# Experts' products in float32r halves, with rounding on ScalarE and subtraction on VectorE

## The diff under test

Each float32 operand of the stage's products is split into a high half, rounded to float32r (ScalarE for weights and tokens, VectorE for the activations), and a low half, the rest, subtracted by VectorE and also float32r. Each product becomes three: high x high, high x low, low x high. Gate and up now stand side by side in one tile, so that one product has 512 columns. The loads have three buffers for blocks instead of four, refilled once the halves are made; the halves have two. The number of blocks goes from 64 to 63, which is the most that the padding can need. GpSimd still writes all descriptors, in another order: the down weights of n + 3, then tokens, gate and up of n + 4.

```diff
@@ constants @@
-NBLK = 2 * S // P + NE
+NBLK = 2 * S // P + NE - 1
@@ stage_experts, tiles @@
-    NB = 4
+    NB, TURN = 3, 6
+    REST = NBLK % TURN + TURN
...
-        wg = st.sb("wg", [P, NB, KD * DE])
-        wu = st.sb("wu", [P, NB, KD * DE])
-        wd = st.sb("wd", [P, NB, KE * D])
-        xT = st.sb("xT", [P, 2, KD, P])
+        w = st.sb("w", [P, NB, 3, KD * DE])
+        wh = st.sb("wh", [P, 2, 3, KD * DE], F32R)
+        wl = st.sb("wl", [P, 2, 3, KD * DE], F32R)
+        xh = st.sb("xh", [P, KD, P], F32R)
+        xl = st.sb("xl", [P, KD, P], F32R)
...
@@ GpSimd @@
-                        pool.wait_ge(y_done, n - (NB - 1))
+                        pool.wait_ge(t_done, n - NB + 1)
+                        pool.wait_ge(gul_v, 4 * (n - NB) + 4)
...
+                def load_d(n, b, c, first=False):
+                    if not first:
+                        pool.wait_ge(dl_ready, 2 * (n - NB) + 2)
+                    nc.gpsimd.tensor_tensor(none[:, 2:3], none[:, 0:1], none[:, 0:1], ALU.add)
+                    pool.indirect_dma_start(w[:, b, 2], None, views["wd"],
+                                            bass.IndirectOffsetOnAxis(ix[:, c, 1:2], 0)).then_inc(wd_loaded[b], 16)
...
@@ TensorE @@
-                    for q, w in enumerate((wg, wu)):
-                        for kd in range(KD):
-                            mm = nc.tensor.matmul(psG[k][:, q], xT[:, k, kd], w[:, b, kd * DE:(kd + 1) * DE],
-                                                  start=(kd == 0), stop=(kd == KD - 1))
+                    for kd in range(KD):
+                        cols = slice(kd * DE, (kd + 1) * DE)
+                        high, low = wh[:, k, 0:2, cols], wl[:, k, 0:2, cols]
+                        nc.tensor.matmul(psG[k][:], xh[:, kd], high, start=(kd == 0), stop=False)
+                        nc.tensor.matmul(psG[k][:], xh[:, kd], low, start=False, stop=False)
+                        mm = nc.tensor.matmul(psG[k][:], xl[:, kd], high, start=False, stop=(kd == KD - 1))
...
                     for half in range(2):
+                        out = psY[:, half * 512:(half + 1) * 512]
                         for j in range(KE):
-                            mm = nc.tensor.matmul(psY[:, half * 512:(half + 1) * 512], aT[:, j],
-                                                  wd[:, b, j * D + half * 512:j * D + (half + 1) * 512],
-                                                  start=(j == 0), stop=(j == KE - 1))
+                            cols = slice(j * D + half * 512, j * D + (half + 1) * 512)
+                            nc.tensor.matmul(out, ah[:, j], wh[:, k, 2, cols], start=(j == 0), stop=False)
+                            nc.tensor.matmul(out, ah[:, j], wl[:, k, 2, cols], start=False, stop=False)
+                            mm = nc.tensor.matmul(out, al[:, j], wh[:, k, 2, cols], start=False, stop=(j == KE - 1))
@@ ScalarE: high halves @@
+                    for i in range(4):
+                        q, cols = piece(i)
+                        nc.scalar.copy(wh[:, k, q, cols], w[:, b, q, cols]).then_inc(guh_ready, 1)
...
+                    for i in range(2):
+                        cols = piece(i)[1]
+                        nc.scalar.copy(wh[:, k, 2, cols], w[:, b, 2, cols]).then_inc(dh_ready, 1)
...
-                    nc.scalar.copy(xT[:, k, KD // 2:KD], psT[:, KD // 2:KD]).then_inc(xT_a, 1)
+                    nc.scalar.copy(xh[:], psT[:]).then_inc(xh_ready, 1)
...
+                    if left > 2:
+                        high_gu(n + 2, (r + 2) % NB, r % 2, 2 * i + (r + 2) // NB + 1)
+                    if left > 1:
+                        exps(n + 1, (r + 1) % 2)
+                    if left > 2:
+                        turned(n + 2)
+                    if left > 1:
+                        high_d(n + 1, (r + 1) % NB, (r + 1) % 2, 2 * i + (r + 1) // NB + 1)
+                    back(n, r % 2, 3 * i + r // 2 + 1)
@@ VectorE: low halves @@
+                    for i in range(4):
+                        q, cols = piece(i)
+                        dve.wait_ge(guh_ready, 4 * n + i + 1)
+                        nc.vector.tensor_tensor(wl[:, k, q, cols], w[:, b, q, cols], wh[:, k, q, cols], ALU.subtract).then_inc(gul_v, 1)
...
-                    nc.vector.tensor_copy(xT[:, k, 0:KD // 2], psT[:, 0:KD // 2]).then_inc(xT_v, 1)
+                    dve.wait_ge(xh_ready, n + 1)
+                    nc.vector.tensor_tensor(xl[:], psT[:], xh[:], ALU.subtract).then_inc(xl_ready, 1)
...
-                    nc.vector.tensor_copy(aT[:], psA[:]).then_inc(aT_ready, 1)
+                    nc.vector.tensor_copy(ah[:], psA[:]).then_inc(ah_ready, 1)
+                    dve.wait_ge(ah_ready, n + 1)
+                    nc.vector.tensor_tensor(al[:], psA[:], ah[:], ALU.subtract).then_inc(aT_ready, 1)
...
                     a_turned(n)
+                    if left > 2:
+                        low_gu(n + 2, (r + 2) % NB, r % 2)
+                    if left > 1:
+                        gated(n + 1, (r + 1) % 2)
+                    if left > 2:
+                        turned(n + 2)
+                    if left > 1:
+                        low_d(n + 1, (r + 1) % NB, (r + 1) % 2)
+                    evacuate(n, r % 2, 3 * i + r // 2 + 1)
```

More of the change, by code:

```diff
@@ L2887, in stage_experts @@
         rt = st.sb("rt", [P, NBLK], I32)
-        none = st.sb("none", [P, 2], I32)
+        none = st.sb("none", [P, 3], I32)
         wi = st.sb("wi", [P, NBLK], I32)
-        ix = st.sb("ix", [P, NB, 2], I32)
+        ix = st.sb("ix", [P, TURN, 2], I32)
         x = st.sb("x", [P, NB, D])
-        wg = st.sb("wg", [P, NB, KD * DE])
-        wu = st.sb("wu", [P, NB, KD * DE])
-        wd = st.sb("wd", [P, NB, KE * D])
-        xT = st.sb("xT", [P, 2, KD, P])
+        w = st.sb("w", [P, NB, 3, KD * DE])
[3 more added lines that the diff above has]
+        xl = st.sb("xl", [P, KD, P], F32R)
         se = st.sb("se", [P, DE])
@@ L2898, in stage_experts @@
         a = st.sb("a", [P, DE])
-        aT = st.sb("aT", [P, KE, P])
+        ah = st.sb("ah", [P, KE, P], F32R)
+        al = st.sb("al", [P, KE, P], F32R)
         y = st.sb("y", [P, 2, D])
@@ L2911, in stage_experts @@
         t_done = st.sem("t_done")
-        xT_a = st.sem("xT_a")
-        xT_v = st.sem("xT_v")
+        xh_ready = st.sem("xh_ready")
+        xl_ready = st.sem("xl_ready")
+        guh_ready = st.sem("guh_ready")
+        gul_v = st.sem("gul_v")
+        dh_ready = st.sem("dh_ready")
+        dl_ready = st.sem("dl_ready")
+        ah_ready = st.sem("ah_ready")
         g_done = st.sem("g_done")
@@ L2929, in stage_experts, with piece @@
         }
+        PIECE = KD * DE // 2
+        def piece(i):
+            return i // 2, slice(i % 2 * PIECE, (i % 2 + 1) * PIECE)
         with nc.Block() as block:
@@ L2936, in _, with load_gu @@
                 pool.wait_ge(c_loaded, 48)
-                def load(n, k, free):
-                    if free:
-                        pool.wait_ge(y_done, n - (NB - 1))
-                    nc.gpsimd.tensor_tensor(ix[:, k, 0:1], rt[:, bass.ds(n, 1)], none[:, 0:1], ALU.add)
-                    nc.gpsimd.tensor_tensor(ix[:, k, 1:2], wi[:, bass.ds(n, 1)], none[:, 0:1], ALU.add).then_inc(ix_ready, 1)
+                def load_gu(n, b, c, first=False):
+                    if not first:
+                        pool.wait_ge(t_done, n - NB + 1)
+                        pool.wait_ge(gul_v, 4 * (n - NB) + 4)
+                    nc.gpsimd.tensor_tensor(ix[:, c, 0:1], rt[:, bass.ds(n, 1)], none[:, 0:1], ALU.add)
+                    nc.gpsimd.tensor_tensor(ix[:, c, 1:2], wi[:, bass.ds(n, 1)], none[:, 0:1], ALU.add).then_inc(ix_ready, 1)
@@ L2944, in load @@
                     pool.wait_ge(ix_ready, n + 1)
                     nc.gpsimd.tensor_tensor(none[:, 1:2], none[:, 0:1], none[:, 0:1], ALU.add)
[L2946 to L2949, removed]
@@ L2950, in load @@
-                    pool.indirect_dma_start(wu[:, k], None, views["wu"], weights).then_inc(gu_loaded[k], 16)
-                    pool.indirect_dma_start(wd[:, k], None, views["wd"], weights).then_inc(wd_loaded[k], 16)
-                for k in range(NB):
[L2954 to L2957, removed]
+                    weights = bass.IndirectOffsetOnAxis(ix[:, c, 1:2], 0)
@@ new lines, in load_gu @@
+                    pool.indirect_dma_start(x[:, b], None, d["hf"], bass.IndirectOffsetOnAxis(ix[:, c, 0:1], 0)).then_inc(x_loaded[b], 16)
+                    pool.indirect_dma_start(w[:, b, 0], None, views["wg"], weights).then_inc(gu_loaded[b], 16)
+                    pool.indirect_dma_start(w[:, b, 1], None, views["wu"], weights).then_inc(gu_loaded[b], 16)
+                def load_d(n, b, c, first=False):
+                    if not first:
+                        pool.wait_ge(dl_ready, 2 * (n - NB) + 2)
+                    nc.gpsimd.tensor_tensor(none[:, 2:3], none[:, 0:1], none[:, 0:1], ALU.add)
+                    pool.indirect_dma_start(w[:, b, 2], None, views["wd"],
```

(152 more changed lines are left out.)

## The program it belongs to

```python
x_rows = x_pad[row_tok].reshape(nb, MOE_BLK, D)        # MOE_BLK 128, D 1024

def expert(args):
    xb, e = args                                       # w_g, w_u: 1024 x 256, w_d: 256 x 1024
    return (jax.nn.silu(xb @ w_g[e]) * (xb @ w_u[e])) @ w_d[e]

y = lax.map(expert, (x_rows, block_e)).reshape(P, D)
out = jnp.zeros((T + 1, D)).at[row_tok].add(y * row_w[:, None])[:T]
```

## Baseline

| what | value |
|---|---|
| time, median of 3 runs | 5048.78 us (5032.15 to 5055.06) |
| the profiled execution | 5055.27 us, span 5053.7 us |
| busy over the span: PE, PEld, DVE, ACT, POOL | 82%, 60%, 51%, 36%, 19% |
| bytes moved | 592.50 MB, mean 117 GB/s |
| experts' stage, slices 32 to 37 of 40 (126 us each) | PE 9 tenths, DVE 2, ACT 1, POOL 3 to 4, DMA 9, 363 to 368 GB/s |

### One profiled run, no edit

How to read it: one execution, slowest core, us unless ns; L and a number is a source line. 1 busy time by engine, 2 the same in 40 slices (tenths; PEclk the granted TensorE clock), 3 DMA queues, 4 the chain that set the end, 5 groups by cost and what they waited for, 6 DMA issues and landing times. The chain is left out here.

```text
span 5053.7 us, 57785 instructions
## 1 busy us (share of the span) xinstructions
PE 4147.5 (82%) x18773; PEld 3013.3 (60%) x18773; DVE 2586.0 (51%) x3834; ACT 1810.5 (36%) x3472; POOL 952.2 (19%) x984
## 2 busy tenths in 40 slices
PE   6999887899997959976452878878886599999588
PEld 5887343566665848854001666656666477777466
DVE  4655888666664320123895777776325122222355
ACT  2221000788885222223100555555211111111355
POOL 0000300000000200000000565554000433333110
PEclk9999898999998979988555889889885799999799
DMA  3121501111112531124302323221441699999432
GB/s 119 61 66 54 140 29 43 25 25 25 25 25 102 173 106 60 60 81 110 88 13 53 76 57 83 67 53 44 177 145 50 253 367 363 368 366 365 158 124 92
DMA packets 246337, 592.50 MB, mean 117 GB/s; under 512 B 65347, under 2 KB 126857, under 8 KB 217277
## 3 DMA queue, kind: packets, MB, share of 16 engines
q1 hardware_dynamic: 194665, 312.95, 19.7%
q0 software_dynamic: 51552, 278.03, 15.7%
HBM read 463.95 MB, written 132.19 MB: 118 GB/s over the span
## 5 line engine op out<-in xcount | busy, mean ns | idle before, releaser
L1016 DVE TENSOR_TENSOR C_el<-C_e,C_eh 128x512 fp32r<-128x512 f32 (+1 forms) x544 | 373.5, 691 | 225.8 <-ACT C_eh L1048 224.6
L2284 DVE TENSOR_TENSOR F_el<-F_e,F_eh 128x512 fp32r<-128x512 f32 (+1 forms) x320 | 341.5, 1076 | 127.2 <-ACT F_eh L2423 121.0
L1047 ACT ACTIVATE C_e<-C_psS 128x512 f32<-128x512 f32 (+1 forms) x544 | 325.8, 599 | 118.5 <-PE C_psS L1067 82.9
L1048 ACT ACTIVATE C_eh<-C_psS 128x512 fp32r<-128x512 f32 (+1 forms) x544 | 321.3, 591 | 0.0
L656 DVE TENSOR_REDUCE B_mx<-B_ps 128x1 f32<-128x1024 f32 x256 | 297.3, 1216 | 27.9 <-PE B_ps L746 26.4
L3086 DVE COPY X_xT<-X_psT 128x512 f32<-128x512 f32 x64 | 44.2, 691 | 488.1 <-PE X_psT L2984 488.1
L337 PE MATMUL A_psG<-A_wh,A_uh 128*128 128x512 f32 (+1 forms) x656 | 251.9, 384 | 23.1 <-DVE A_wl L397 7.9
L846 PE MATMUL M_ps<-M_kb,M_qb 96*128 96x512 bf16 (+2 forms) x320 | 147.2, 555 | 148.7 <-DVE M_mx L872 78.8
L2422 ACT ACTIVATE F_e<-F_psS 128x512 f32<-128x512 f32 (+1 forms) x320 | 172.8, 540 | 222.8 <-PE F_psS L2542 199.7
L1066 PE MATMUL C_psS<-C_qs,C_kh 128*128 128x512 f32 (+1 forms) x544 | 219.1, 403 | 40.8 <-DVE C_qs L995 40.8
L338 PE MATMUL A_psG<-A_wl,A_uh 128*128 128x512 f32 (+1 forms) x656 | 248.5, 379 | 0.0
(11 more groups left out here) (500 smaller groups left out, 9712.6 us busy)
## 6 DMA issues: line engine op xcount, KB each, us to landing
y<-X_y SPq DMA_DIRECT2D x64, 512.0 KB, 4.7
F_xs<-xm SPq DMA_DIRECT2D x64, 256.0 KB, 3.4
A_late<-in_w_in SPq DMA_DIRECT2D x8, 1152.0 KB, 5.1
A_x<-in_x SPq DMA_DIRECT2D x16, 512.0 KB, 4.6
gates<-A_late SPq DMA_DIRECT2D x16, 512.0 KB, 2.7
C_qq<-hT POOLq DMA_DIRECT2D x32, 256.0 KB, 4.4
O_mixed<-attn SPq DMA_DIRECT2D x32, 256.0 KB, 3.9
O_gt<-gates SPq DMA_DIRECT2D x16, 512.0 KB, 4.6
```

Source lines behind the costliest of these rows:

```text
L1016: nc.vector.tensor_tensor(el[0:rows, slot], e[0:rows, slot], eh[0:rows, slot], ALU.subtract).then_inc(el_done, 1)
L1047: nc.scalar.activation(e[0:rows, slot], psS[slot][0:rows], ACT.Exp)
L1048: nc.scalar.activation(eh[0:rows, slot], psS[slot][0:rows], ACT.Exp).then_inc(e_done, 1)
L2284: nc.vector.tensor_tensor(el[:, slot, 0:width], e[:, slot, 0:width], eh[:, slot, 0:width], ALU.subtract).then_inc(el_done, 1)
```

## Timing with the edit

Run time went down by 1.5%.

The changed kernel takes 4967.07 us (median of 4 runs, 4959.98 to 4970.72) against 5045.25 us before (4 runs, 5032.15 to 5055.06). The ratio is 0.9845, interval 0.9819 to 0.9871: 78 us faster, outside the range that was given. The profiled executions, spans 4964.7 and 5053.7 us, differ by 89 us; the one of before lies at the upper end of its runs.

The account below looks back on a forecast made before the run. It took DMA (11.0 us a block) and VectorE (10.9) as bounds, 11.1 with friction: a gain of 34 us, less about 8 for the start and 6 for clock and buffers, net -20, giving 5028 us, 8 in 10 between 4995 and 5110.

Parts of the forecast that it names:

- TensorE's new time: Experts' stage: 36 float32r products and ten transposes need 8.4 + 1.1 = 9.5 us a block on TensorE.
- VectorE as the engine that takes over: Experts' stage: VectorE becomes the second limit, 10.9 us a block, nearly without idle time, just under the DMA's 11.0.
- the DMA limit: Experts' stage: 4.19 MB a block at 366 GB/s, only 4 per cent unused, so no block below about 11.0 us.
- The second term that was mis-sized: VectorE per block: seven operations at 1.224 us, one at 0.691, four at about 0.42, in all 10.9 us.
- 0.2 us of friction: Experts' stage: some friction on top of VectorE's 10.9 us, so that a block was taken as 11.1 us.
- the forecast's own sum: Experts' stage: 63 x 11.1 = 699 against 64 x 11.46 = 733, less about 8 and 6 us, net -20 us.
- 8 us for the start: Stage start: gives back about 8 us, since the first weights must be rounded and subtracted before the first product.
- 6 us for the clock and the load buffers: Experts' stage: 6 us more allowed for a lower TensorE clock in its new gaps and the three load buffers.
- The forecast's way to the other side: Writing descriptors holds VectorE up: 12.5 to 13 us a block, kernel about 5120 us; slower by over 0.5%: 0.30.
- the row of 1.278 us: Attention stage, GpSimd also working: float32r subtractions of SBUF operands averaged 1.278 us for 512 elements, cited for a VectorE hold-up.

## Looking back

### Why the forecast had the direction and not the size

The main cause: before the change TensorE alone set the pace of the experts' stage, 11.46 us a block for 64 blocks. Three float32r products in place of each float32 one took it to about 9.5 us, and the pace passed to VectorE at 10.12 us a block. Over 62 periods that is 83 us, plus 11.5 for the block dropped at the old period (put back alone into the changed kernel, it cost 9.9 us), less 7.4 us at the start and 2.5 in the first blocks. The sum is 85 us, and the traces show the stage 85 us shorter. The profiled executions as a whole differ by 89 us, the medians by 78, and the interval of the ratio spans 65 to 91 us. The profiled execution of before, 5055 us, was 10 us above its median. Runs of the kernel before scatter from 5031 to 5062 us: in its seven later ones the time fell in the order in which the mean granted clock rose, from 5062 us at 0.877 to 5031 at 0.885. In which stages they differ is not shown.

TensorE's new time, 9.5 us a block, was right, and so was VectorE as the engine that takes over. In the changed kernel 9.6 us pass from the first product of a gate and up to the end of the activations' transposes, then TensorE idles 0.54 us, and the period of 10.12 is full.

The step that failed first was the DMA limit. In the steady stage of the kernel before, the DMA engines were busy for 0.96 of the time and moved 366 GB/s; the forecast took this for a limit that nearly coincides with TensorE's, with 4 per cent left, so that no faster engine could bring a block below 11.0 us. The busy share was read as if it were in proportion to the rate. The runs show 422 GB/s instead, 9.94 us a block, well below TensorE's 11.46. When half of the gate and up products was left out of the old kernel, with loads and buffers as they were, it moved 422 GB/s, took 9.94 us a block and came to 4949 us from 5046. The share stood at 1.02 then, 6 per cent above 0.96, while the rate was 15 per cent higher. It overstates further down too: when the changed kernel no longer reloaded the down weights, the share was still 0.91 at 311 GB/s. The trace before had a sign in it: the rate swung from 319 to 395 GB/s between slices of 14 us, where in the kernel at the limit it was flat, 419 to 426 in slices of 12 us, and the loads landed 7 to 11 us after their issue (medians by kind), where at the limit they took 14 to 19. The Trainium skill, "DMA: Bandwidth & Descriptors", Measured, gives 425 GB/s for a load of 16 MB into SBUF with the pair's other core idle; the 422 GB/s here are close to it.

The second term that was mis-sized is VectorE's. Its twelve operations of a block (seven of 1024 elements, one of 512, four of 256) were added at their recorded lengths, 10.9 us, with 0.2 us of friction on top. The recorded lengths came true, 1.217 us for a subtraction of 1024 elements against 1.224 forecast. But the sum did not, since the record of one operation runs on while the next has begun. The timeline of the changed kernel, VectorE and GpSimd, has four subtractions in a row in 4.62 us:

```profile
4284.67 4.62 DVE L3157 TENSOR_TENSOR X_wl<-X_w,X_wh 128x1024 fp32r<-128x1024 f32 x4
...
4284.75 1.18 POOL L2957 TENSOR_TENSOR X_ix<-X_rt,X_none 128x1 int32<-128x1 int32 x1
```

Four times 1.217 is 4.87; each next one starts (4.62 - 1.22) / 3 = 1.13 us after the last, so 0.08 us of each record overlaps. Over twelve operations, with VectorE busy for 506.56 of 510 us, a block took 10.12 us, 0.8 less than the sum. Of the friction hardly anything came, VectorE idled 0.07 us a block. The Trainium skill, "Perfetto Trace Analysis", Optimizing Scalar/DVE Operations, gives an access overhead of about 60 ns for a VectorE operation on SBUF, and says that the profiler records about twice that, because the half in which the write is acknowledged overlaps with the next instruction. By that about 0.06 us of each record would overlap, an estimate; this trace has 0.08.

Either error alone would have held the forecast at 10.9 to 11.0 us a block. With 10.12 in place of 11.1 the forecast's own sum, with its 8 us for the start and 6 us for the clock and the load buffers, is 63 x 10.12 + 14 = 652 against 733, a gain of 81 us, which lies within the 65 to 91 us that were measured.

That VectorE is the limit after the change was shown from both sides. With the down weights no longer reloaded, a quarter of the bytes gone, the time stayed (4963 against 4967 us, and 635.8 us from the first to the last product of gate and up in both) with VectorE busy for 466.81 of 470 us. With the two subtractions for the down weights left out, the period fell, but only to 9.96 us, where the DMA binds at 421 GB/s: the two limits stand 0.2 us apart.

The forecast's way to the other side was that GpSimd, writing descriptors, holds VectorE up, with 12.5 to 13 us a block and about 5120 us in all (its own sum gives 5117 to 5148 for these periods). It did not come. It went the other way: VectorE held GpSimd up. The index additions of GpSimd took 0.19 us before and 1.10 now, the tokens' descriptors 0.95 and 1.70, while VectorE's subtractions kept their 1.217 us. This cost almost nothing, as the loads are issued blocks ahead: over 510 us ScalarE waited 1.6 us in all for weights. What had slowed the subtractions in the attention stage of the kernel before is in its timeline:

```profile
2803.96 0.69 DVE L2284 TENSOR_TENSOR F_el<-F_e,F_eh 128x512 fp32r<-128x512 f32 x1 [1.23 <-ACT F_eh L2423]
...
2805.38 2.97 POOL L2137 TENSOR_TENSOR F_xs<-F_xs,F_cw 128x512 f32<-128x512 f32 x2 [13.82 <-DMA F_gb<-G]
2805.40 1.80 DVE L2284 TENSOR_TENSOR F_el<-F_e,F_eh 128x512 fp32r<-128x512 f32 x1
```

The same subtraction takes 0.69 us alone and 1.80 us beside an arithmetic operation of GpSimd on 512 elements. Of the 157 subtractions of this form that have a row of their own in the timeline of the kernel before, the 70 with no GpSimd operation beside them took 0.67 to 0.69 us, and so did the 16 beside nothing but a transfer that GpSimd issued; the 71 beside its arithmetic had a median of 1.18 us, up to 12.35. So the row of 1.278 us was a price of GpSimd's arithmetic, and writing descriptors, which GpSimd does for every block of the changed kernel, lengthened nothing on VectorE. The Trainium skill, "SBUF — State Buffer", SBUF: two separate sides, describes this as an exclusive lock between a VectorE operation with two inputs in SBUF (the on-chip buffer, in which weights and halves lie here) and a GpSimd operation that reads SBUF, held by whichever starts first for the whole instruction. The traces fit that: GpSimd's one-element additions were stretched to 1.10 us beside subtractions of 1.22 us with both inputs in SBUF. With the down weights not reloaded they fell beside VectorE operations that read PSUM and took 0.19 us again, though VectorE was as busy, and there the gate weights' descriptors, beside such subtractions, took 1.57 us in place of 0.94.

The start was forecast to give back 8 us, since the first weights must be rounded and subtracted before the first product, and gave back 7.4: the weights were there at 3967.7 us, and the first product came at 3974.7. Another 6 us were allowed for a lower TensorE clock and for the three load buffers. In the steady part nothing of it appeared, the granted clock was 1.00. In the stretch from 3955 to 4030 us it was 0.81 against 0.87 before, and the first blocks took 2.5 us more; how much of that is the clock's is not shown.

### What to carry to other kernels

Do not read the rest of a DMA busy share as what is left of the rate. Look at the rate in short slices and at the time from issue to landing: in these traces the rate swung wherever another engine set the pace, and was flat, with loads landing late, in the two kernels in which the DMA did. If the sum hangs on it, the cheapest proof is a kernel whose engine work is cut while its loads stay. For an engine that will run without gaps, take the distance between starts of neighbouring operations, not the sum of recorded durations, and check which limit stands right behind: here relieving VectorE further can win only 0.2 us a block.

### What the runs showed of the hardware

- One core's 16 DMA engines moved 422 GB/s of indirect loads (8 KB rows of weights, 4 KB rows of tokens) and stores together, flat, under two different schemes of buffers (422 with the shortened TensorE, 421 without the low half of the down weights). The busy share stood at 1.02 then, and at 0.91 for 311 GB/s.
- GpSimd's one-element additions took 1.10 us in place of 0.19 when they fell beside VectorE subtractions with both inputs in SBUF, and those were not lengthened (1.217 us). In the kernel without reloads of the down weights the additions fell elsewhere and took 0.19 us, with VectorE as busy and its subtractions again at 1.217 us.
- VectorE subtractions of 1024 elements started 1.13 us apart, though each was recorded with 1.22.
- The store of a block took a median of 4.7 us to land before and 8.0 us after, which looks like the higher rate; but with the down weights not reloaded it took 10.2 us at only 311 GB/s. No steady wait was for a store, and the cause stays open.
